# A hybrid trunk block with 16 experts: expert weights read in shorter runs, and the attention bias built from a repeated table on another queue

## The chip, the cores and the metric

The kernel runs on one core of one Trainium2 chip. The core has five engines with queues of their own: PE (TensorE, matrix products), DVE (VectorE), ACT (ScalarE), POOL (GpSimd) and SP (SyncE, which here only issues DMAs). They run beside each other and wait for each other through semaphores. Sixteen DMA engines move data between the chip's memory (HBM) and the on-chip SBUF. PE writes its results to PSUM.

The metric is the device time of one execution in microseconds; less is better.

## The reference

One layer over 512 tokens of width 1024, in fp32: a mixer of three branches with gates, then a mixture of 16 experts, and a final norm.

```python
def hybrid_mixer(xn, ...):
    proj = xn @ w_in                       # q k v u sv xg xr and three gates
    a_out = chunked_rel_attention(q, k, v, rel_bias)
    b_out = chunked_spatial_gating(u, sv, sgu_norm_g, sgu_w, sgu_b)
    c_out = jax.nn.gelu(xg) * rg_lru(causal_depthwise_conv(xr, conv_w, conv_b), ...)
    gates = jax.nn.sigmoid(gl.reshape(b, s, N_BRANCH, D_MODEL) + b_gate)
    merged = gates[:, :, 0] * (a_out @ w_branch[0]) + ...   # three branches
    return merged @ w_out

# in chunked_rel_attention
    rel = jnp.clip(q_pos[:, None] - k_pos[None, :], -REL_CLIP, REL_CLIP) + REL_CLIP
    bias = rel_bias.astype(jnp.float32)[:, rel]             # 8 heads, 257 distances

def hierarchical_moe(x, ...):              # top 2 of the 4 experts of one group
    for e in range(N_EXPERTS):
        h = jax.nn.silu(xt @ w_gate[e]) * (xt @ w_up[e])
        y = y + combine[:, e:e + 1] * (h @ w_down[e])

x = x + hybrid_mixer(rms_norm(x, norm1_g[l]), ...)
x = x + hierarchical_moe(rms_norm(x, norm2_g[l]), ...)
return rms_norm(x, final_norm_g)
```

## The kernel before

**Split products.** Every large product is made of three: each fp32 operand is split into a high part (ACT, a copy that rounds) and a low part (the difference, made by POOL or DVE), and `three` (L946 to L948) multiplies high by high, high by low and low by high. All weights come in blocks of 512 KB (128 partitions x 1024). SP loads a block into `raw`, ACT makes `w_hi` (`split_hi`, L331; L338 in the loops), and then `split_lo` makes `w_lo`: POOL (L343) for all blocks of the first half, DVE (L349) for those of the expert loops. Four slots hold the split parts, so the high part of block b waits until PE is done with block b - 4, and SP's load of block b waits for the low part of block b - 4 (`lo_wait`).

**The stages.** (1) x is squared (ACT), normed (DVE, L1284), turned by PE and split into `xn_hi` (ACT) and `xn_lo` (DVE, L1274). (2) Blocks 0 to 3 give sv, blocks 4 to 7 give v (`rows_block`, 24 products each, 128 x 512). (3) Four rounds of five column blocks, blocks 8 on, with attention, the gating and the recurrence between them. (4) Gates and branch products, then `w_out`. (5) x2 is normed (DVE, L1520), turned, routed. (6) The experts: tiles of 128 token slots, 16 of them in this run, each with 12 blocks: 8 of gate and up, and 4 of the down weights of the tile before. x of a tile is loaded from `slots`, turned (L1170) and split; the hidden values are made by DVE (`hidden`, L1669), turned (L1177) and split. SP loads a block into one of two sets of 12 buffers, `even_buf` and `odd_buf`, once the low part of the block that was there two tiles before is made. (7) Every token gathers its two results, and the final norm ends the kernel.

**Where the expert weights lie.** The product sums over the rows of a weight matrix in steps of 128. Before, row 8p + k (4p + k for the down weights) goes to partition p, so that a block reads 4 KB in one run in each partition; to match, DVE writes the normed x2 (L1520) and the hidden values (L1669) with their columns in another order, in strides of 128 numbers.

**The bias table.** Attention adds a bias that depends on the distance alone. ACT loads `rel_bias` (8 heads x 257) into 8 partitions of `probs`, DVE fills up the last value (L1263), ACT writes the table of 8 x 384 to DRAM (`toep`, L646), and SP reads it back into `bias`, every partition starting one number later (L410). The distance then runs backwards, so DVE reads `bias` backwards (L1350). POOL masks the bias after the low part of block 8 (L540).

**Order on POOL's queue** at the start: four small powers (L529), the low parts of blocks 0 to 2, a memset of a buffer that SP then stores as zeros (L534), the low parts of blocks 3 to 8, the mask of the bias, and on.

Of the kernel before, what the change touches and what calls it, by code (L numbers as in the profile page):

```python
# [22 lines left out]
F32 = mybir.dt.float32  # L23
# [7 lines left out]
P = 128  # L31
# [63 lines left out]
def build(nc, a, out):  # L95

    slots = nc.dram_tensor("slots", [SLOT_TILES * P, D], F32, kind="Internal").ap()
    toep = nc.dram_tensor("toep", [HEADS, 3 * P], F32, kind="Internal").ap()
# [7 lines left out]
    with ctx:  # L106
# [40 lines left out]
        with ExitStack() as s1:  # L147
# [14 lines left out]
            xrT = sb(s1, "xrT", [P, CONV + 4 + TOK])  # L162
# [6 lines left out]
            sb(s1, "pad_b1", [P, AREA_B - (NT * AW + 4 * P + 4 * P + AW + 2 * NPAIR * P + CONV + 4 + 7 * TOK)])  # L169
# [6 lines left out]
        with ExitStack() as s2:  # L176
# [15 lines left out]
            sb(s2, "to_line", [P, 8])  # L192
# [32 lines left out]
        def y_hi(t):  # L225
# [10 lines left out]
            "g1_in chan_in diag_in sgu_in relb_in toep_filled toep_out bias_in bias_done route_in g2_in "  # L236
# [126 lines left out]
        def _(sp):  # L363
# [154 lines left out]
        def _(pool):  # L518
# [114 lines left out]
        def _(act):  # L633

            act.dma_start(g1_rows[:, :], a["norm1_g"][0:1, :].broadcast_to([P, D])).then_inc(S["g1_in"], 16)
            act.dma_start(probs[0:HEADS, 0, 0:2 * CLIP + 1], a["rel_bias"][0]).then_inc(S["relb_in"], 16)
# [79 lines left out]
            for j in range(NPAIR):  # L716
                for r in range(PER_PAIR):
# [6 lines left out]
                    if r == KK:  # L724
# [3 lines left out]
                        take(b - 1, xrT[:, CONV - 1:CONV - 1 + TOK], ACT.Copy)  # L728
# [87 lines left out]
            for b in range(B_OUT + AHEAD, B_EXP):  # L816
                split_hi(b)
                if b == B_OUT + AHEAD:
# [4 lines left out]
                    act.dma_start(router_w[:, :, 0:NG], a["router_grp_w"][0].rearrange("(p k) n -> p k n", p=P))\  # L823
# [940 lines left out]
```

## Time and profile before

| | us |
|---|---|
| median of 3 runs (lowest, highest) | 874.33 (873.91, 878.39) |
| the profiled execution | 874.33 |
| its span, first to last instruction | 872.6 |
| PE busy | 802.7 (92%) |
| DVE busy | 505.6 (58%) |
| ACT busy | 448.7 (51%) |
| POOL busy | 217.7 (25%) |
| mean granted clock of PE, as a share of full speed | 0.964 |

A profile's page shows the busy time of each engine, the chain of work that ended last, and groups of instructions by line. Busy times of PE are modelled: products overlap, so the step from one start to the next tells what a product costs. Timelines and stretches are counted in us from the start of the span, 1.7 us of the execution lie outside it.

### The profile page before, as it was taken

To read this page: it belongs to the slowest core of one execution; us is meant where nothing else is said; L and a number is where in the kernel's file an instruction comes from. 1 tells how busy PE (TensorE), PEld (TensorE's weight loads), DVE (VectorE), ACT (ScalarE), POOL (GpSimd) and SP (SyncE) were. 2 spreads that over 40 slices of the span, in tenths; PEclk is the share of its full clock that TensorE was granted. 3 is DMA by queue.
4 is the path that set the end of the run, shared out by engine and by line. 5 is a ranking of instruction groups with operands and counts; after the bars stand their busy time and mean duration, and the time that the engine had idled before them with its cause. 6 is when DMAs were issued, how large, how long until landed. Compare 5 with 4: busy or idle time off the path is not lost.

```text
span 872.6 us, 10602 instructions
## 1 busy us (share of the span) xinstructions
PE 802.7 (92%) x3635; PEld 631.5 (72%) x3635; DVE 505.6 (58%) x649; ACT 448.7 (51%) x580; POOL 217.7 (25%) x126
## 2 busy tenths in 40 slices
PE   4999999999989999999999966899999999999970
PEld 3887666676756888888887766688787788877750
DVE  6613647657472231213032345689998999988965
ACT  5344536454642232323222231688788887887842
POOL 5554323222232344444442334000000000000013
PEclk9999999999989999999999976899999999999995
DMA  9565351512120353333339265899999999975945
GB/s 308 175 242 195 118 193 49 194 51 70 49 73 28 94 190 100 96 97 97 97 97 305 86 225 206 314 391 396 412 396 391 412 391 415 387 306 180 375 148 213
DMA packets 102056, 186.76 MB, mean 214 GB/s; under 512 B 9148, under 2 KB 61956, under 8 KB 102020
## 3 DMA queue, kind: packets, MB, share of 16 engines
q1 hardware_dynamic: 94580, 167.82, 53.4%
q10 hardware_dynamic: 5136, 10.08, 3.1%
q0 software_dynamic: 2304, 8.39, 2.6%
q8 instruction: 22, 0.36, 0.2%
q14 instruction: 14, 0.11, 0.0%
HBM read 158.99 MB, written 27.28 MB: 213 GB/s over the span
## 4 chain that ended last, share of the span: by engine, by line
PE 78%; DVE 7%; issue 4%; ACT 4%; ACTq 2%; POOL 2%; DMA 2%; DVEq 0%; SPq 0%
PE ps L946 23%; PE ps L948 22%; PE ps L947 22%; PE ps L1029 2%; PE ps L1009 2%; PE ps L1170 2%; PE ps L1018 1%; DVE w_lo L349 1%; POOL w_lo L343 1%; ACTq L827 1%; PE ps L1118 1%; ACT w_hi L338 1%; DVE rgate L1401 1%; PE ps L1177 1%; DMA x<-in_x 1%
## 5 line engine op out<-in xcount | busy, mean ns | idle before, releaser
L343 POOL TENSOR_TENSOR w_lo<-raw,w_hi 128x1024 fp32r<-128x1024 f32 x72 | 176.0, 2448 | 291.2 <-ACT w_hi L331 291.2
L331 ACT ACTIVATE w_hi<-raw 128x1024 fp32r<-128x1024 f32 x73 | 76.7, 1056 | 169.5 <-PE ps L948 155.1
L946 PE MATMUL ps<-xn_hi,w_hi 128*128 128x512 f32 x352 | 143.8, 409 | 0.0
L948 PE MATMUL ps<-xn_hi,w_lo 128*128 128x512 f32 x352 | 137.4, 390 | 0.0
L947 PE MATMUL ps<-xn_lo,w_hi 128*128 128x512 f32 x352 | 137.3, 390 | 0.0
L946 PE MATMUL ps<-w_hi,xT_hi 128*128 128x512 f32 x256 | 105.7, 413 | 9.4 <-DVE xT_lo L1654 6.8
L948 PE MATMUL ps<-w_hi,xT_lo 128*128 128x512 f32 x256 | 102.7, 401 | 0.0
L947 PE MATMUL ps<-w_lo,xT_hi 128*128 128x512 f32 x256 | 102.4, 400 | 0.0
L946 PEld LDWEIGHTS ps<-xn_hi,w_hi 128*128 128x128 f32 x352 | 66.1, 188 | 26.8 <-issue 13.8
L613 POOL DMA_INDIRECT raw_mg<-slots,slot_idx x7 | 6.9, 986 | 304.7 <-ACTq L929 297.1
L948 PEld LDWEIGHTS ps<-xn_hi,w_lo 128*128 128x128 f32 x352 | 66.1, 188 | 14.4
L947 PEld LDWEIGHTS ps<-xn_lo,w_hi 128*128 128x128 f32 x352 | 66.2, 188 | 13.1 <-issue 1.0
L349 DVE TENSOR_TENSOR w_lo<-raw_mg,w_hi 128x1024 fp32r<-128x1024 f32 x57 | 68.0, 1222 | 4.9 <-ACT w_hi L338 2.4
L946 PEld LDWEIGHTS ps<-w_hi,xT_hi 128*128 128x128 f32 x256 | 49.2, 192 | 25.6 <-DVE w_lo L349 8.1
L1464 DVE SCALAR_TENSOR_TENSOR macc<-raw,ps 128x512 f32<-128x512 f32 x16 | 11.0, 688 | 96.5 <-PE ps L948 96.3
L338 ACT ACTIVATE w_hi<-raw_mg 128x1024 fp32r<-128x1024 f32 x57 | 59.7, 1057 | 12.0 <-PE ps L948 12.0
L349 DVE TENSOR_TENSOR w_lo<-raw,w_hi 128x1024 fp32r<-128x1024 f32 x43 | 51.3, 1221 | 11.2 <-ACT w_hi L338 11.1
L948 PEld LDWEIGHTS ps<-w_hi,xT_lo 128*128 128x128 f32 x256 | 49.0, 191 | 11.7
L947 PEld LDWEIGHTS ps<-w_lo,xT_hi 128*128 128x128 f32 x256 | 49.4, 193 | 10.4
L946 PE MATMUL ps<-w_hi,hT_hi 128*128 128x512 f32 x128 | 52.4, 410 | 2.9 <-DVE hT_lo L1661 2.9
L338 ACT ACTIVATE w_hi<-raw 128x1024 fp32r<-128x1024 f32 x43 | 44.0, 1055 | 15.6 <-PE ps L948 15.6
L948 PE MATMUL ps<-w_hi,hT_lo 128*128 128x512 f32 x128 | 51.0, 398 | 0.0
(260 smaller groups left out, 1466.1 us busy)
## 6 DMA issues: line engine op xcount, KB each, us to landing
raw<-in_w_in SPq DMA_DIRECT2D x52, 512.0 KB, 3.8
raw_mg<-in_exp_w_down SPq DMA_DIRECT2D x36, 512.0 KB, 7.6
raw<-in_exp_w_gate SPq DMA_DIRECT2D x28, 512.0 KB, 8.9
raw_a<-in_exp_w_gate SPq DMA_DIRECT2D x27, 512.0 KB, 8.6
raw_c<-in_exp_w_up SPq DMA_DIRECT2D x27, 512.0 KB, 7.4
slots<-raw SPq DMA_DIRECT2D x24, 512.0 KB, 6.4
raw_mg<-in_exp_w_up SPq DMA_DIRECT2D x21, 512.0 KB, 8.3
raw<-in_exp_w_up SPq DMA_DIRECT2D x16, 512.0 KB, 7.9
```

Of the source, the lines that this page charges most:

```text
L331: nc.scalar.activation(w_hi[:, b % HI_SLOTS, :], raw_buf(b), ACT.Copy)\
L338: nc.scalar.activation(w_hi[:, (8 + r) % HI_SLOTS, :], buf, ACT.Copy).then_inc(S["hi_act"], 1)
L343: eng.tensor_tensor(w_lo[:, b % HI_SLOTS, :], raw_buf(b), w_hi[:, b % HI_SLOTS, :].bitcast(F32), ALU.subtract)\
L349: eng.tensor_tensor(w_lo[:, (8 + r) % HI_SLOTS, :], place(at, r)[0], w_hi[:, (8 + r) % HI_SLOTS, :].bitcast(F32), ALU.subtract)\
L827: act.dma_start(router_b[:, 0:NG], a["router_grp_b"][0:1, :].broadcast_to([P, NG]))\
L946: pe.matmul(dst, hi_l, hi_r, start=start, stop=False)
L947: pe.matmul(dst, hi_l, lo_r, start=False, stop=False)
L948: return pe.matmul(dst, lo_l, hi_r, start=False, stop=stop)
L1009: pe.matmul(ps[:, 4 + n % 2, 0:(i + 1) * P], qT[hp, jp % 2, i * P:(i + 1) * P], kT[hp, jp % 2, 0:(i + 1) * P], start=True, stop=True).then ...
L1029: mm = pe.matmul(ps[DH * h:DH * (h + 1), 7, i * P:(i + 1) * P], v_rows[:, kt, (2 * jp + h) * DH:(2 * jp + h + 1) * DH], probsT[:, kt * P:( ...
L1170: mm = pe.transpose(ps[:, 3 + k // 4, (k % 4) * P:(k % 4 + 1) * P], rows[:, k * P:(k + 1) * P], ident[:, :])
L1464: dve.scalar_tensor_tensor(out=macc[:, 1, :], in0=gate_buf[:, g % 3, :], scalar=1.0, in1=ps[:, 2 + c, :], op0=ALU.add, op1=ALU.mult)\
```

## The change

The change has five parts.

1. **Bias table.** `toep` becomes 8 x 128 x 384: the table of a head stands there 128 times. DVE copies it, the distances turned round, from row 1 of `probs` to row 0, after the fourth `xn_lo`. POOL, not ACT, writes it, waits for it, and issues the read into `bias`, which was SP's. The mask of the bias moves from behind block 8 to behind block 4. `bias` now runs forwards.
2. **Expert weights.** Row 128k + p goes to partition p. A block is two runs of 2 KB in each partition (`rows2`). The four down blocks of a tile each hold one half of the columns and two steps of the sum, where each held all columns and one step.
3. **DVE.** x2 and the hidden values are written in their own order. The router's weights are loaded to match.
4. **Start.** The first `xn_lo` moves ahead of the fourth norm; ACT no longer waits for the table.
5. **Pads.** `xrT` loses 5 numbers, and `to_line`, 8 numbers wide, goes.

```diff
-    toep = nc.dram_tensor("toep", [HEADS, 3 * P], F32, kind="Internal").ap()
+    toep = nc.dram_tensor("toep", [HEADS, P, 3 * P], F32, kind="Internal").ap()
-            xrT = sb(s1, "xrT", [P, CONV + 4 + TOK])
+            xrT = sb(s1, "xrT", [P, CONV - 1 + TOK])
-            sb(s2, "to_line", [P, 8])
...
-                sp.dma_start(bufs[r], src).then_inc(sems[r], 16)
+                sp.dma_start(bufs[r].rearrange("p (k n) -> p k n", k=2), src).then_inc(sems[r], 16)
...
-                    return w_g[e].rearrange("(p k) n -> p (k n)", k=KD)[:, 1024 * r:1024 * (r + 1)]
+                    return rows2(w_g[e], 2 * r, 0)
-                    return w_u[e].rearrange("(p k) n -> p (k n)", k=KD)[:, 1024 * (r - 4):1024 * (r - 3)]
+                    return rows2(w_u[e], 2 * (r - 4), 0)
-                return w_d[before].rearrange("(p k) n -> p (k n)", k=DE // P)[:, 1024 * (r - 8):1024 * (r - 7)]
+                return rows2(w_d[before], 2 * (r % 2), 512 * ((r - 8) // 2))
...
-            sp.wait_ge(S["toep_out"], 16)
-            sp.dma_start(bias[:, :, :], bass.AP(toep.tensor, 1, [[1, P], [3 * P, HEADS], [1, 2 * P]]))\
-              .then_inc(S["bias_in"], 16)
...
+            pool.wait_ge(S["toep_rev"], 2)
+            pool.dma_start(toep, probs[0:HEADS, 0, 0:3 * P].unsqueeze(1).to_broadcast([HEADS, P, 3 * P])).then_inc(S["toep_out"], 16)
+            pool.wait_ge(S["toep_out"], 16)
+            pool.dma_start(bias[:, :, :], bass.AP(toep.tensor, P - 1, [[3 * P - 1, P], [3 * P * P, HEADS], [1, 2 * P]]))\
+                .then_inc(S["bias_in"], 16)
+
             pool.memset(gate_buf[:, 0:2, :], 0.0).then_inc(S["zero_done"], 1)
             for b in range(AHEAD, B_PAIR + AHEAD):
                 split_lo(pool, b)
-                if b == B_PAIR:
+                if b == AHEAD + 1:
                     pool.wait_ge(S["bias_in"], 16)
-                    pool.memset(bias[0:CHUNK, :, 0:CHUNK], NEG).then_inc(S["bias_done"], 1)
+                    pool.memset(bias[0:CHUNK, :, 3 * CHUNK:4 * CHUNK], NEG).then_inc(S["bias_done"], 1)
...
-            act.wait_ge(S["toep_filled"], 1)
-            act.dma_start(toep, probs[0:HEADS, 0, 0:3 * P]).then_inc(S["toep_out"], 16)
...
-            def up_block(slot, bank, k0):
+            def expert_block(slot, bank, k0, n_k, hi, lo):
                 for kk in range(2):
                     k = k0 + kk
-                    mm = three(ps[:, bank, :], xT_hi[:, k, :], xT_lo[:, k, :],
+                    mm = three(ps[:, bank, :], hi[:, k, :], lo[:, k, :],
...
-            for t in range(NT):
+                if t >= 2:
+                    x_lo(t - 2)
+            for t in range(NT - 2, NT):
                 x_lo(t)
+            dve.wait_ge(S["relb_in"], 16)
+            dve.tensor_copy(probs[0:HEADS, 0, 0:P - 1],
+                            probs[0:HEADS, 1, 2 * CLIP:2 * CLIP + 1].to_broadcast([HEADS, P - 1]))\
+               .then_inc(S["toep_rev"], 1)
+            dve.tensor_copy(probs[0:HEADS, 0, P - 1:3 * P], probs[0:HEADS, 1, 2 * CLIP::-1])\
+               .then_inc(S["toep_rev"], 1)
...
-                                              scalar=DH ** -0.5, in1=bias[:, h, near - 1::-1],
+                                              scalar=DH ** -0.5, in1=bias[:, h, 2 * P - near:],
...
-                dve.scalar_tensor_tensor(out=xn2[:, t, :].rearrange("q (k p) -> q p k", k=KD),
-                                         in0=x_rows[:, t, :].rearrange("q (p k) -> q p k", k=KD),
...
+                dve.scalar_tensor_tensor(out=xn2[:, t, :], in0=x_rows[:, t, :], scalar=stat[:, 5, t:t + 1],
+                                         in1=g2_rows[:, :], op0=ALU.mult, op1=ALU.mult)\
...
-                dve.tensor_tensor(hid[:, :].rearrange("q (k p) -> q p k", k=DE // P),
...
+                dve.tensor_tensor(hid[:, :], silu[:, :], ps[:, 1, :], ALU.mult).then_inc(S["hid_done"], 1)
```

On POOL's queue, at the start of the program, before the change; L343 is a low part, L534 the memset for the zeros, L540 the mask of the bias:

```order
L343 TENSOR_TENSOR w_lo<-raw,w_hi 128x1024 [waits hi_act] x3
L534 MEMSET raw 128x1024
L343 TENSOR_TENSOR w_lo<-raw,w_hi 128x1024 [waits hi_act] x6
L540 MEMSET bias 64x8x64 [waits bias_in]
L543 AFFINE_SELECT sgu_wT<-sgu_wT 128x512 [waits sguT_done]
```

And now; a low part is L342 there, the memset L537, the mask L543:

```order
L342 TENSOR_TENSOR w_lo<-raw,w_hi 128x1024 [waits hi_act] x3
L532 DMA toep<-probs 1024x1x384 [waits toep_rev]
L534 DMA bias<-toep 128x8x256 [waits toep_out]
L537 MEMSET raw 128x1024
L342 TENSOR_TENSOR w_lo<-raw,w_hi 128x1024 [waits hi_act] x2
L543 MEMSET bias 64x8x64 [waits bias_in]
L546 AFFINE_SELECT sgu_wT<-sgu_wT 128x512 [waits sguT_done]
L342 TENSOR_TENSOR w_lo<-raw,w_hi 128x1024 [waits hi_act] x6
```

Two transfers, each behind a wait, now stand between the low part of block 2 and that of block 3, and the wait for the bias stands four blocks earlier.

On DVE's queue, in the same stretch, before (L1263 fills the table, L1284 is a norm, L1274 an `xn_lo`):

```order
L1263 COPY probs<-probs 8x127 [waits relb_in]
L1269 TENSOR_SCALAR stat<-stat 128x1 [waits x0_sq_done,g1_in]
L1269 TENSOR_SCALAR stat<-stat 128x1 [waits x0_sq_done]
L1284 SCALAR_TENSOR_TENSOR x<-x,stat,g_rows 128x1024 [waits x0_rstd]
L1269 TENSOR_SCALAR stat<-stat 128x1 [waits x0_sq_done]
L1284 SCALAR_TENSOR_TENSOR x<-x,stat,g_rows 128x1024 [waits x0_rstd]
L1269 TENSOR_SCALAR stat<-stat 128x1 [waits x0_sq_done]
L1284 SCALAR_TENSOR_TENSOR x<-x,stat,g_rows 128x1024 [waits x0_rstd] x2
L1274 TENSOR_TENSOR xn_lo<-ps,xn_hi 128x8x128 [waits xn_hi_done] x4
L1291 COPY par<-ps 128x56 [waits sguT_ps]
```

And now, from the third norm on (L1272 is a norm, L1262 an `xn_lo`, L1281 and L1284 write the table):

```order
L1272 SCALAR_TENSOR_TENSOR x<-x,stat,g_rows 128x1024 [waits x0_rstd]
L1262 TENSOR_TENSOR xn_lo<-ps,xn_hi 128x8x128 [waits xn_hi_done]
L1272 SCALAR_TENSOR_TENSOR x<-x,stat,g_rows 128x1024 [waits x0_rstd]
L1262 TENSOR_TENSOR xn_lo<-ps,xn_hi 128x8x128 [waits xn_hi_done] x3
L1281 COPY probs<-probs 8x127 [waits relb_in]
L1284 COPY probs<-probs 8x257
L1287 COPY par<-ps 128x56 [waits sguT_ps]
```

The work on the table went from the front of DVE's queue to behind the last `xn_lo`, and one `xn_lo` stands ahead of the last norm.

## Rows read from the trace of the kernel before

**Rows 1.** Chain of waits by engine; a stretch: busy, clock, DMA share, GB/s.

```profile
PE 78%; DVE 7%; issue 4%; ACT 4%; ACTq 2%; POOL 2%; DMA 2%; DVEq 0%; SPq 0%
...
640.00:680.00 40.00, 39.73 (x186) 31.97 (x185) 36.56 (x33) 32.66 (x37) 0.00 (x0) 1.00 1.02 402
```

**Rows 2.** Timeline of POOL: start, length, engine, line, operation, output<-input.

```profile
13.56 8.06 POOL L343 TENSOR_TENSOR w_lo<-raw,w_hi 128x1024 fp32r<-128x1024 f32 x3
21.55 0.97 POOL L534 MEMSET raw<- 128x1024 f32 x1
27.32 7.11 POOL L343 TENSOR_TENSOR w_lo<-raw,w_hi 128x1024 fp32r<-128x1024 f32 x3 [4.80 <-ACT w_hi L331]
```

**Rows 3.** Timeline of PE: the first products of blocks 2 and 3.

```profile
30.09 0.39 PE L946 MATMUL ps<-w_hi,xn_hi 128*128 128x512 f32 x1
...
35.53 0.39 PE L946 MATMUL ps<-w_hi,xn_hi 128*128 128x512 f32 x1
```

**Rows 4.** DMA issues: KB, us to landing; and landings of L372.

```profile
bias<-toep SPq DMA_DIRECT2D x1, 1024.0 KB, 6.5
...
DMA to landing us min/median/max: 3.3/3.7/10.9
```

**Rows 5.** Timeline of DVE, 5 to 26 us.

```profile
6.31 0.22 DVE L1263 COPY probs<-probs 8x127 f32<-8x127 f32 x1 [4.24 <-DMA probs<-in_rel_bias]
...
10.64 1.28 DVE L1284 SCALAR_TENSOR_TENSOR x<-x,stat,g_rows 128x1024 f32<-128x1024 f32 x1 [0.35 <-POOL stat L529]
...
13.63 3.38 DVE L1284 SCALAR_TENSOR_TENSOR x<-x,stat,g_rows 128x1024 f32<-128x1024 f32 x1 [0.44 <-POOL stat L529]
16.93 4.61 DVE L1274 TENSOR_TENSOR xn_lo<-ps,xn_hi 128x1024 fp32r<-128x1024 f32 x4
```

**Rows 6.** A stretch, columns as in rows 1: 10 to 15 us.

```profile
10.00:15.00 5.00, 4.66 (x24) 4.54 (x24) 4.21 (x6) 4.67 (x8) 4.05 (x4) 1.00 1.05 392
```

**Rows 7.** DMA queues, 13.8 to 14.0 us (q10: ACT's): packets, MB, share.

```profile
q10 hardware_dynamic: 9, 0.01, 17.5%
```

**Rows 8.** Groups of POOL: busy us, mean ns | idle before.

```profile
L586 POOL DMA_INDIRECT slots<-xn,slot_idx x8 | 7.9, 984 | 13.2 <-DVE slot_idx L1624 11.1 <-issue 2.1
```

**Rows 9.** Timeline of PE: first and twelfth product from 541.48 us on.

```profile
541.48 0.79 PE L946 MATMUL ps<-w_hi,xT_hi 128*128 128x512 f32 x1 [3.65 <-DVE xT_lo L1654]
...
546.34 0.63 PE L948 MATMUL ps<-w_hi,xT_lo 128*128 128x512 f32 x1
```

**Rows 10.** Timeline at 509 us: last norm of x2, PE behind it.

```profile
509.27 1.97 DVE L1520 SCALAR_TENSOR_TENSOR xn<-x_rows,stat,g_rows 128x1024 f32<-128x1024 f32 x1 [0.66 <-POOL stat L575]
...
511.31 1.10 PE L1127 MATMUL ps<-ident,xn 128*128 128x128 f32 x8 [2.18 <-DVE xn L1520]
```

**Rows 11.** Groups of DVE: 600 to 760 us, and 60 to 455 us.

```profile
L1669 DVE TENSOR_TENSOR hid<-silu,ps 128x512 f32<-128x512 f32 x9 | 9.9, 1100 | 0.0
...
L1661 DVE TENSOR_TENSOR hT_lo<-ps,hT_hi 128x512 fp32r<-128x512 f32 x9 | 6.2, 684 | 0.0
...
L1350 DVE SCALAR_TENSOR_TENSOR probs<-ps,bias 128x256 f32<-128x256 f32 x16 | 6.8, 423 | 3.6 <-PE ps L1009 3.2
```

**Rows 12.** Timeline of one period of the expert stage, all engines.

```profile
640.09 0.60 PE L1177 MATMUL ps<-ident,hid 128*128 128x128 f32 x4
...
647.35 0.33 SPq L460 DMA_DIRECT2D xn<-slots  x1
...
657.21 0.50 PE L946 MATMUL ps<-w_hi,xT_hi 128*128 128x512 f32 x1 [0.27 <-DVE w_lo L349]
...
658.70 0.60 PE L1177 MATMUL ps<-ident,hid 128*128 128x128 f32 x4
```

**Rows 13.** Timeline of PE at 559 us.

```profile
559.46 0.50 PE L946 MATMUL ps<-w_hi,xT_hi 128*128 128x512 f32 x1 [3.17 <-DVE xT_lo L1654]
```

**Rows 14.** DMA at 560 to 760 us in 40 slices: GB/s.

```profile
GB/s 323 419 410 355 368 419 417 348 394 420 410 410 416 419 384 356 419 414 412 409 419 388 335 419 419 410 397 420 421 351 365 419 415 409 417 419 362 356 406 419
```

**Rows 15.** Landing of the rows of x issued at 647.35 us.

```profile
DMA to landing us min/median/max: 5.7/5.7/5.7
```

More of the change, by code:

```diff
@@ L168, in build @@
             gu = sb(s1, "gu", [P, TOK])
-            sb(s1, "pad_b1", [P, AREA_B - (NT * AW + 4 * P + 4 * P + AW + 2 * NPAIR * P + CONV + 4 + 7 * TOK)])
+            sb(s1, "pad_b1", [P, AREA_B - (NT * AW + 4 * P + 4 * P + AW + 2 * NPAIR * P + CONV - 1 + 7 * TOK)])
             br_hi = sb(s1, "br_hi", [P, 3, NPAIR, TOK], F32R)
@@ L635, in _ @@
             act.dma_start(g1_rows[:, :], a["norm1_g"][0:1, :].broadcast_to([P, D])).then_inc(S["g1_in"], 16)
-            act.dma_start(probs[0:HEADS, 0, 0:2 * CLIP + 1], a["rel_bias"][0]).then_inc(S["relb_in"], 16)
+            act.dma_start(probs[0:HEADS, 1, 0:2 * CLIP + 1], a["rel_bias"][0]).then_inc(S["relb_in"], 16)
             for t in range(NT):
@@ L727, in _ @@
                             act.wait_ge(S["conv_done"], j)
-                        take(b - 1, xrT[:, CONV - 1:CONV - 1 + TOK], ACT.Copy)
+                        take(b - 1, xrT[:, CONV - 1:], ACT.Copy)
                     if r == QQ:
@@ L822, in _ @@
                     act.dma_start(g2_rows[:, :], a["norm2_g"][0:1, :].broadcast_to([P, D])).then_inc(S["g2_in"], 16)
-                    act.dma_start(router_w[:, :, 0:NG], a["router_grp_w"][0].rearrange("(p k) n -> p k n", p=P))\
+                    act.dma_start(router_w[:, :, 0:NG], a["router_grp_w"][0].rearrange("(k p) n -> p k n", p=P))\
                        .then_inc(S["route_in"], 16)
-                    act.dma_start(router_w[:, :, NG:], a["router_exp_w"][0].rearrange("(p k) n -> p k n", p=P))\
+                    act.dma_start(router_w[:, :, NG:], a["router_exp_w"][0].rearrange("(k p) n -> p k n", p=P))\
                        .then_inc(S["route_in"], 16)
@@ L1178, in turn_h @@
                 mm.then_inc(S["hT_ps"], 1)
-            def up_block(slot, bank, k0):
+            def expert_block(slot, bank, k0, n_k, hi, lo):
                 for kk in range(2):
                     k = k0 + kk
-                    mm = three(ps[:, bank, :], xT_hi[:, k, :], xT_lo[:, k, :],
+                    mm = three(ps[:, bank, :], hi[:, k, :], lo[:, k, :],
                                w_hi[:, slot, kk * 512:(kk + 1) * 512], w_lo[:, slot, kk * 512:(kk + 1) * 512],
-                               k == 0, k == KD - 1)
-                mm.then_inc(S["w_used"], 1)
-            def down_block(slot, k):
-                for half in range(2):
-                    mm = three(ps[:, 5 + half, :], hT_hi[:, k, :], hT_lo[:, k, :],
-                               w_hi[:, slot, half * 512:(half + 1) * 512],
-                               w_lo[:, slot, half * 512:(half + 1) * 512],
-                               k == 0, k == DE // P - 1)
+                               k == 0, k == n_k - 1)
                 mm.then_inc(S["w_used"], 1)
@@ L1206, in _ @@
                 lo_wait(pe, B_EXP + r)
-                up_block(r % HI_SLOTS, r // 4, 2 * (r % 4))
+                expert_block(r % HI_SLOTS, r // 4, 2 * (r % 4), KD, xT_hi, xT_lo)
             turn_x(x_odd, S["x_odd_in"], 16)
@@ L1226, in tile @@
                     if r < 8:
-                        up_block(slot, r // 4, 2 * (r % 4))
+                        expert_block(slot, r // 4, 2 * (r % 4), KD, xT_hi, xT_lo)
                     else:
-                        down_block(slot, r - 8)
+                        expert_block(slot, 5 + (r - 8) // 2, 2 * (r % 2), DE // P, hT_hi, hT_lo)
             tile(at_odd(0))
@@ L1245, in _ @@
                 lo_wait_loop(pe, tiles, r)
-                down_block((8 + r) % HI_SLOTS, r)
+                expert_block((8 + r) % HI_SLOTS, 5 + r // 2, 2 * (r % 2), DE // P, hT_hi, hT_lo)
         @block.vector
@@ L1348, in bias_and_max @@
                     link(dve.tensor_scalar(dst[:, 0:w - near], ps[:, 4 + buf, 0:w - near], DH ** -0.5,
-                                           bias[:, h, 2 * P - 1:2 * P], ALU.mult, ALU.add))
+                                           bias[:, h, 0:1], ALU.mult, ALU.add))
                 link(dve.scalar_tensor_tensor(out=dst[:, w - near:w], in0=ps[:, 4 + buf, w - near:w],
-                                              scalar=DH ** -0.5, in1=bias[:, h, near - 1::-1],
+                                              scalar=DH ** -0.5, in1=bias[:, h, 2 * P - near:],
                                               op0=ALU.mult, op1=ALU.add))
```

12 lines of the change are left out of this document (1 added, 11 removed).

## The prediction

> **What bounds the kernel now.** I read the page's chain of waits first: PE carries 78% of it, DVE 7%, and every other engine less [rows 1]. The stretches say the same: at 640 to 680 us PE is busy 39.73 of 40 us [rows 1]. So nearly everything that delays PE is added to the end, and what does not delay it costs nothing. The profiled execution took 874.33 us (span 872.6, 1.7 around it); that is also the median of the three runs, so my sum stands on the median.
>
> Two places matter besides. In that same stretch the DMA engines are full too (share 1.02, 402 GB/s) [rows 1]. And in the first 60 us PE lives from hand to mouth on POOL, which makes the low half of every weight block: it needs the low half of block 3 at 35.53 us, and POOL has it by about 29.7 [rows 2, 3].
>
> **The change, part 1: the bias table on POOL's queue.** Before, ACT writes 12 KB of table and SP reads 1 MB of bias back, 6.5 us to landing [rows 4]; nobody waits for either. Now POOL issues both, between the low halves of blocks 2 and 3, and waits for the first to land before it issues the second. Behind that wait stand on POOL the second issue, the memset that SP's zero stores wait for, and the low halves of block 3 onwards; behind those stand PE, and SP's load of block 7. The table is also 128 times larger: 8 x 128 x 384 x 4 B = 1.57 MB, read from the same 8 partitions.
>
> When does POOL get there? It ends the low half of block 2 at 21.6 us [rows 2]. DVE now copies the table after the fourth xn_lo. That ended at 21.5 before [rows 5]; moving the first xn_lo ahead of the last norm takes nothing away, as that norm took 3.38 us instead of 1.28 beside POOL's first low half anyway [rows 5]. Two copies of 8 partitions at about 0.22 each [rows 5] follow: 22.0 us.
>
> How long does the table take? This is the unknown that decides. From below: 1.57 MB at the 392 GB/s of 10 to 15 us, when the queue carried mostly 2 KB rows [rows 6], is 4.0 us. From above: the only transfer of the trace that reads these 8 partitions is the old table. In the 0.2 us from 13.8 to 14.0 us ACT's queue moved 9 packets [rows 7], the eight of 1.5 KB and one more, so 12.3 KB in 0.2 us: 61 GB/s, which makes 25.6 us of 1.57 MB. That is an estimate, and the burst was too short to tell a lasting rate; each engine's share of the DMA work could also be ready ahead. I take 25.6, because it is the row of the same source and the same packet size, and 4.0 is a rate of transfers that touch all 128 partitions. The Trainium skill, "SBUF — State Buffer", section "Door 1: The DMA port swizzle", says that partitions 0 to 7 lie on two of 16 ports of about 27 GB/s each. By it the table would take 29 us, and the whole would come to about 900 us.
>
> The sum, on the clock of the trace: ready 22.0; issue 1.0 (an indirect DMA holds POOL 984 ns [rows 8]); transfer 25.6; fixed part of a landing 2.0 (512 KB land in 3.3 us at the least [rows 4], of which 1.3 are bytes at 392 GB/s). POOL wakes at 50.6. Then the second issue: 1024 pieces where the indirect one has 128, so between 0.98 and eight times that, 7.9; I take 2.0, since a part of the 0.98 is fixed. Memset 0.97 and low half 2.4 [rows 2]: block 3 is ready at 56.0 instead of being wanted at 35.53. **PE stands still for 20.5 us.** Nothing hides it, as the low half of block 3 is the next thing that PE can do. It happens once: after it POOL makes a low half in 2.4 us and PE uses one in 5.44 (24 products from 30.09 to 35.53 [rows 3]). The second wait, for the bias, now behind block 4, ends about 8 us after 50.6 and delays block 5 to some 63 us, which PE wants at 67 or later. SP's load of block 7 waits for block 3, lands 4 us later and is needed four blocks on; the loads of blocks 4 to 6 share the DMA engines with the table, and none of them is wanted before 56 us.
>
> **The clock.** After a wait PE does not resume at full speed: at 541.48 us, behind a wait of 3.65 us, the products follow each other at 0.44 us (the first and the twelfth, 4.86 us apart, stand in [rows 9]) instead of the 0.23 of [rows 3]: the lower of the two levels. Twelve of them at 0.20 us extra are 2.4 us, with the first one's start 2.5. The same after a wait of 20 us is likely: **+2.5** (bounds 0, and 5 if the low level lasts twice as long).
>
> **Part 2: contiguous writes on DVE.** Normalising x2 wrote its output in strides, 1.97 us in the last of four; the same operation in order takes 1.28 [rows 5, 10]. PE waits for that one with nothing else to do (2.18 us [rows 10]), and the others have work beside them: **-0.7**. The gating product (L1669) takes 1100 ns where the contiguous difference of the same size takes 684 [rows 11]. In the steady part nobody waits for it: PE's one gap in a tile ends on the w_lo before 657.21 [rows 12], and that w_lo came late for ACT's hi part, not for DVE, which stood idle. Only at the stage's start does it count, ahead of an xT_lo that PE waits 3.17 us for [rows 13]: **-0.4**. At the end of the kernel PE has other work while it runs.
>
> **Part 3: weights in 2 KB runs.** No issue is added or removed; each of the 192 expert loads has twice the descriptors. A tile moves 6.29 MB of weights and 1.05 MB of rows in and out. At the full 4 KB rate, 419 GB/s in the best slices [rows 14], that is 17.5 us of the 18.6 us period (from 640.09 to 658.70 [rows 12]). At the 392 of 2 KB rows the weights alone take 16.0, the rest 2.5: 18.5 us. So the engines have next to nothing to spare, but still fit. If they fall behind, there is store: the weights have two tiles of buffers, and the rows of x, the tighter case, are issued at 647.35, as soon as PE has turned the rows before, land 5.7 us later and are wanted at the next turn, some 17 us after their issue: 11 us of slack [rows 12, 15]. **0**, with a rival below. The skill's "DMA: Bandwidth & Descriptors", section "Why small descriptors are slow", puts the fixed cost at about three cycles a packet; by that 2 KB runs lose 2%, the rows show 6 to 7%, and the rows decide.
>
> **Part 4: the rest.** Forward instead of backward reading of the bias: 423 ns for 256 columns backward, 684 for 512 forward [rows 11], the same rate and a fixed part: 0. The other order of the down blocks has the same 24 products. In the built program xn, br, xT and raw_c move by 32 bytes for the pads that go; no row shows what that costs, so 0, and rival C bounds it. ACT loses its wait for the table, which cost it nothing. Router weights in another order land while PE has other work.
>
> **Sum.** 874.3 + 20.5 + 2.5 - 0.7 - 0.4 = **896.2 us**.
>
> **The rivals.** *A: the table moves fast, not slower.* If the 8 partitions give the rate of all (4.0 us), block 3 is ready at 34.4, before PE wants it, and the result is 874.3 - 1.1 = 873.2. At half of that rate (8.0 us) it is ready at 38.4: 2.9 us of wait, 876.1. For it: the burst of 9 packets took 17.5% of 16 engines' time over 0.2 us, 62 ns a packet; 1.5 KB in 62 ns is 25 GB/s, what one of 16 engines does at 392 to 419 GB/s in all. Against it: 9 packets cannot show a queue. It decides from a transfer of 5 us on. *B: the expert stage becomes DMA-bound.* If 2 KB runs hold only 360 GB/s there, a tile needs 17.5 + 2.5 = 20.0 us, 1.4 more than now; 11 us of slack last 8 tiles, the five or so left cost 7 us: 903 with the stall, 880 without. Against it: 392 was held over 5 us. *C: PE reads the shifted tiles more slowly.* 1344 products have xn or br as the moving operand; 7 ns each would be 9 us, 906 in all. Nothing in the trace shows it.
>
> **How the numbers follow.** Forecast 0.66, own range 889 to 903 (transfer 20 to 29 us, second issue 1 to 8, clock 0 to 5). A 0.24: 873 to 877. B 0.06, C or something else slower 0.04. As A alone holds more than 0.2, the range reaches over it: 872.5 to 905. Half a percent is 4.4 us, about what a measurement can tell from no change. A falls within it, nearly whole; so faster 0.03, same 0.23, slower 0.74.
>
> **What would show it.** In the changed profile: POOL's low half of block 3 starting near 54 us, PE's longest wait of some 20 us for POOL's w_lo with DMA on toep as the cause on POOL, and products at 0.44 us after it; x2's norms at 1.28; a tile period of 18.6 us with loads landing in 8 to 12 us. A table that lands before 30 us makes the forecast wrong (rival A); a period over 19 us, or ACT waiting for raw, makes it B.

## The result, and the profile after

| | before | changed |
|---|---|---|
| median of 4 runs, us (lowest, highest) | 874.98 (873.91, 878.39) | 904.01 (902.82, 906.14) |
| ratio, 95% interval | | 1.0327 (1.0292 to 1.0363) |
| span of the profiled execution | 872.6 | 900.3 |
| PE busy | 802.7 | 811.4 |
| DVE busy | 505.6 | 488.2 |

The changed kernel is 3.3% slower, 29 us by the medians and 27.7 us between the two profiled spans. The forecast was 896.2 with a range of 872.5 to 905. The largest step happened where it was forecast, and it was 4 us longer. Three others that were not in the sum happened too: 8 us lost by the pads, 4.2 us gained by four waits that went away, and 2.6 us of clock that came back.

The chain of waits of the changed kernel, by engine and by line. DMA had 2% before:

```profile
PE 78%; DVE 6%; DMA 6%; ACT 4%; issue 3%; POOL 1%; ACTq 1%; SPq 0%; DVEq 0%
PE ps L946 23%; PE ps L948 22%; PE ps L947 22%; DMA toep<-probs 4%; PE ps L1029 2%; PE ps L1009 2%; PE ps L1170 1%; PE ps L1018 1%; DVE w_lo L348 1%; PE ps L1118 1%; PE ps L1193 1%; DMA raw<-in_w_in 1%; ACT w_hi L337 1%; DVE rgate L1397 1%; PE ps L1177 1%
```

4% of 900 us is the write of the table. The timeline of POOL, from its third low part on (start, length, then the wait ahead of it in brackets), answers to [rows 2]:

```profile
19.24 2.40 POOL L342 TENSOR_TENSOR w_lo<-raw,w_hi 128x1024 fp32r<-128x1024 f32 x1
22.23 1.34 POOL L532 DMA_DIRECT2D toep<-probs  x1 [0.59 <-DVE probs L1284]
56.13 0.98 POOL L534 DMA_DIRECT2D bias<-toep  x1 [32.56 <-DMA toep<-probs]
57.10 0.97 POOL L537 MEMSET raw<- 128x1024 f32 x1
58.02 4.66 POOL L342 TENSOR_TENSOR w_lo<-raw,w_hi 128x1024 fp32r<-128x1024 f32 x2
```

And the timeline of PE at the same place, which answers to [rows 3]:

```profile
35.36 0.40 PE L948 MATMUL ps<-w_hi,xn_lo 128*128 128x512 f32 x1
60.42 0.80 PE L946 MATMUL ps<-w_hi,xn_hi 128*128 128x512 f32 x1 [24.66 <-POOL w_lo L342]
61.01 0.63 PE L947 MATMUL ps<-w_lo,xn_hi 128*128 128x512 f32 x1
61.44 0.63 PE L948 MATMUL ps<-w_hi,xn_lo 128*128 128x512 f32 x1
```

POOL stands 32.56 us at the table, PE 24.66 us at POOL, and then some 13 products are 0.43 us apart, the lower level of the clock. The DMA queues from 27 to 55 us show who moved (q0 is POOL's; packets, MB, share of 16 engines):

```profile
DMA packets 314, 1.44 MB, mean 51 GB/s; under 512 B 3, under 2 KB 3, under 8 KB 313
...
q0 software_dynamic: 313, 1.42, 47.5%
```

51 GB/s, with next to nothing else on the engines. In the trace's single packets (4608 bytes each, three repeats of a head) the first few took 0.18 us, nearly all later ones 0.69 us, and seven to eight were under way at a time. A DMA engine by itself moves such a packet fast; together they queue for something that they share.

**Where the time went.** PE does the same work in the same order in both traces, so the same product can be looked up in both. Its distance shows what each stretch cost:

| product, us before | us after | distance | gained or lost since the row above |
|---|---|---|---|
| 31.68 (block 2) | 31.62 | -0.1 | |
| 35.53 (block 3, first) | 60.42 | 24.9 | +24.9: the wait for POOL |
| 45.28 (block 4) | 73.25 | 28.0 | +3.1: low clock 2.7, the rest slower products as in the next rows |
| 285.58 | 314.53 | 29.0 | +1.0: slower products, less waits for others |
| 448.55 | 482.30 | 33.8 | +4.8: slower products, 720 of them |
| 475.98 | 509.94 | 34.0 | +0.2 |
| 494.42 | 524.21 | 29.8 | -4.2: four waits for POOL's low parts are gone |
| 511.31 (x2 turned) | 540.40 | 29.1 | -0.7: the last norm of x2 |
| 545.91 (first expert blocks) | 573.47 | 27.6 | -1.5: 1.1 of it low clock behind a wait, for 7 products instead of 12 |
| 565.99 | 591.95 | 26.0 | -1.6: wait 2.83 instead of 3.17, and no low clock behind it (8 products before) |
| 835.56 (last full tile) | 862.82 | 27.3 | +1.3: 0.09 us a tile |

The slower products are plain in a stretch in which PE does nothing but products of 128x512, 600 of them. First the kernel before, then the changed one (timeline of PE, first and last):

```profile
312.55 0.39 PE L947 MATMUL ps<-xn_lo,w_hi 128*128 128x512 f32 x1
...
448.55 0.39 PE L947 MATMUL ps<-xn_lo,w_hi 128*128 128x512 f32 x1
```

```profile
342.30 0.39 PE L947 MATMUL ps<-xn_lo,w_hi 128*128 128x512 f32 x1
...
482.30 0.39 PE L947 MATMUL ps<-xn_lo,w_hi 128*128 128x512 f32 x1
```

136.00 us became 140.00: 0.2267 us a product became 0.2333. That is rival C of the prediction, with its size of 7 ns. (The lengths in the rows are modelled and don't show it; the starts do.)

The four waits that are gone lead back to ACT. The timeline of ACT before the change, at the issues for the router (ACTq rows are issues that hold the engine):

```profile
460.05 0.65 ACTq L823 DMA_DIRECT2D router_w<-in_router_grp_w  x1
460.72 1.01 ACTq L825 DMA_DIRECT2D router_w<-in_router_exp_w  x1
461.77 10.42 ACTq L827 DMA_DIRECT2D router_b<-in_router_grp_b  x1
472.23 1.31 ACTq L829 DMA_DIRECT2D router_b<-in_router_exp_b  x1
473.56 0.76 ACTq L831 DMA_DIRECT2D gf_rows<-in_final_norm_g  x1
474.43 3.90 ACT L331 ACTIVATE w_hi<-raw 128x1024 fp32r<-128x1024 f32 x4 [14.15 <-issue]
```

Behind that POOL makes its four low parts from 475.57 on, back to back, and PE waits for each:

```profile
478.01 0.50 PE L946 MATMUL ps<-w_hi,mg_hi 128*128 128x512 f32 x1 [0.96 <-POOL w_lo L343]
```

Three more such waits of 0.67 or 0.68 us follow, 2.34 us apart, POOL's pace instead of PE's 1.36. After the change the same issues hold ACT for a shorter time:

```profile
495.30 6.36 ACTq L827 DMA_DIRECT2D router_b<-in_router_grp_b  x1
501.69 0.70 ACTq L829 DMA_DIRECT2D router_b<-in_router_exp_b  x1
502.41 0.68 ACTq L831 DMA_DIRECT2D gf_rows<-in_final_norm_g  x1
503.20 2.01 ACT L330 ACTIVATE w_hi<-raw 128x1024 fp32r<-128x1024 f32 x2 [8.99 <-issue]
```

Two things changed that could do this, the order of the router's weights and the length of the runs in which the expert weights come: SP issues the first of those at the same time. The DMA queues in 6 us in which both are busy (q1 is SP's with the weights, q10 ACT's with the router's small pieces; packets, MB, share), in the kernel before at 466 to 472 us:

```profile
q1 hardware_dynamic: 649, 2.38, 97.3%
q10 hardware_dynamic: 647, 0.01, 6.0%
```

And in the changed kernel at 500 to 506 us:

```profile
q1 hardware_dynamic: 1103, 2.13, 97.8%
q10 hardware_dynamic: 1102, 0.03, 12.7%
```

Small pieces and packets of weights go one for one. A packet of weights is mostly 4 KB before and takes 0.16 us; now it is 2 KB and takes 0.08 us. So 108 small pieces a us got through before and 184 now, while their number and sizes are the same in both (1152 of 16 bytes and 1152 of 64). The 2 KB runs of part 2 therefore let ACT go sooner. They need not be the whole reason: ACT was let go when some 750 pieces had gone through before and some 530 now, and the traces do not show what sets that number. No run has one of the two changes without the other.

**The expert stage** held. Its DMA view from 590 to 780 us, which answers to [rows 14]:

```profile
DMA packets 36065, 74.50 MB, mean 392 GB/s; under 512 B 2271, under 2 KB 2271, under 8 KB 36061
...
raw_mg<-in_exp_w_down SPq DMA_DIRECT2D x25, 512.0 KB, 12.1
```

The same kind of load took 7.5 us to landing before and takes 12.1 now, and PE waits for none of them.

### The profile page after: what moved, and what is told of

Read it like the earlier page. It is cut to its first block, busy times and chain, and to the rows that moved or that the text cites. A ratio compares the mean times of both kernels' runs of the same rounds, so it can differ in the third digit from the quotient of the medians.

```text
span 900.3 us, 10613 instructions
## 1 busy us (share of the span) xinstructions
PE 811.4 (90%) x3635; PEld 631.8 (70%) x3635; DVE 488.2 (54%) x650; ACT 449.1 (50%) x580; POOL 220.1 (24%) x128
## 4 chain that ended last, share of the span: by engine, by line
PE 78%; DVE 6%; DMA 6%; ACT 4%; issue 3%; POOL 1%; ACTq 1%; SPq 0%; DVEq 0%
PE ps L946 23%; PE ps L948 22%; PE ps L947 22%; DMA toep<-probs 4%; PE ps L1029 2%; PE ps L1009 2%; PE ps L1170 1%; PE ps L1018 1%; DVE w_lo L348 1%; PE ps L1118 1%; PE ps L1193 1%; DMA raw<-in_w_in 1%; ACT w_hi L337 1%; DVE rgate L1397 1%; PE ps L1177 1%
## 5 line engine op out<-in xcount | busy, mean ns | idle before, releaser
L342 POOL TENSOR_TENSOR w_lo<-raw,w_hi 128x1024 fp32r<-128x1024 f32 x72 | 176.2, 2451 | 285.2 <-ACT w_hi L330 285.2
L946 PEld LDWEIGHTS ps<-xn_hi,w_hi 128*128 128x128 f32 x352 | 66.0, 187 | 28.5 <-issue 13.8
L348 DVE TENSOR_TENSOR w_lo<-raw,w_hi 128x1024 fp32r<-128x1024 f32 x43 | 51.3, 1220 | 13.8 <-ACT w_hi L337 13.8
L947 PE MATMUL ps<-w_lo,hT_hi 128*128 128x512 f32 x128 | 51.4, 402 | 0.0
## 6 DMA issues: line engine op xcount, KB each, us to landing
raw_a<-in_exp_w_gate SPq DMA_DIRECT2D x27, 512.0 KB, 12.1
raw_mg<-in_exp_w_up SPq DMA_DIRECT2D x21, 512.0 KB, 11.3
raw<-in_exp_w_up SPq DMA_DIRECT2D x16, 512.0 KB, 11.4
```

The source lines that it names most:

```text
L342: eng.tensor_tensor(w_lo[:, b % HI_SLOTS, :], raw_buf(b), w_hi[:, b % HI_SLOTS, :].bitcast(F32), ALU.subtract)\
L348: eng.tensor_tensor(w_lo[:, (8 + r) % HI_SLOTS, :], place(at, r)[0], w_hi[:, (8 + r) % HI_SLOTS, :].bitcast(F32), ALU.subtract)\
L946: pe.matmul(dst, hi_l, hi_r, start=start, stop=False)
L947: pe.matmul(dst, hi_l, lo_r, start=False, stop=False)
```

## The experiments

Each kernel was run against the kernel before on the same chip; ratios are to that, with a 95% interval.

**Which part costs what.** Four kernels take the change apart.

The pads alone, out of the kernel before:

```diff
-            xrT = sb(s1, "xrT", [P, CONV + 4 + TOK])
+            xrT = sb(s1, "xrT", [P, CONV - 1 + TOK])
-            sb(s2, "to_line", [P, 8])
```

> The kernel before with the two pads removed (part 5 alone). Theory (line offset): br, xn, xT, hT and the buffers behind them start 32 bytes into a 64-byte line instead of on one, and a product that reads one of them costs 0.2333 us instead of 0.2267, as in the trace of the changed kernel (0.2335 from 24.62 to 35.36 us, 0.2267 before). Laid against each other, the two traces drift apart by 6.5 us between 38 and 475 us this way, give back 4.0 us at 478 to 485 us, where PE before waited for POOL, and drift by 1.2 us more in the expert stage: 875.0 + 3.7 = 878.7 us, and 0.2333 us a product before 475 us. Rival (something else in the change, such as the table's traffic or the later start): 875.0 us and 0.2267 us.

Measured: 884.28 us, ratio 1.0093 (1.0067 to 1.0119). The 600 products take 140.00 us, as in the changed kernel. The cause is right, the size is not: it costs 8 us and not 3.7. The 4 us that I had let POOL give back belong to parts 2 and 3, which this kernel does not have: its issue of the groups' bias holds ACT for 11.33 us and the four waits are there.

The pads alone, put back into the changed kernel (the edit above, turned round):

> The changed kernel with the two pads put back (all parts but 5). Line offset: 0.2267 us a product in the first 475 us, 904.0 - 3.7 = 900.3 us. Rival: 904.0 us, and the products stay at 0.2333.

Measured: 899.44 us, ratio 1.0255 (1.0222 to 1.0287), against 1.0327 with the pads out: 6.3 us less. The 600 products take 136.00 us again, and 14 tiles of the expert stage (first to fifteenth turn of the hidden values) 258.5 us instead of 259.7, as long as before. So the 0.09 us a tile are of the pads, not of the 2 KB runs.

The table alone, in the kernel before (the lines of part 1 of the diff):

> The kernel before with part 1 alone: the large table on POOL's queue, pads, weights and router as before. Theory: 24.9 us of standstill before block 3 and 2.5 us of slow products, nothing given back: 27.4 us above the kernel before, 902.4 us if that is 875.0. Rival (part of the stall is absorbed later by POOL-bound places): under 900 us.

Measured: 902.02 us, ratio 1.0292 (1.0269 to 1.0315), that is 25.6 us (23.5 to 27.6). Its trace puts block 3 at 61.29 us, 25.8 late, and after the low clock everything is 28.0 us late; the expert stage gets 0.6 us back where the first waits fall otherwise. Expected were 27.4 us, which the interval still holds; against the rival, a stall that is partly absorbed later, speaks the trace, which shows no more than those 0.6 us.

Parts 2 and 3 alone, in the kernel before (weights in 2 KB runs, contiguous writes, the router's weights in the matching order):

```diff
-                sp.dma_start(bufs[r], src).then_inc(sems[r], 16)
+                sp.dma_start(bufs[r].rearrange("p (k n) -> p k n", k=2), src).then_inc(sems[r], 16)
...
-                    act.dma_start(router_w[:, :, 0:NG], a["router_grp_w"][0].rearrange("(p k) n -> p k n", p=P))\
+                    act.dma_start(router_w[:, :, 0:NG], a["router_grp_w"][0].rearrange("(k p) n -> p k n", p=P))\
```

> The kernel before with parts 2 and 3 alone: expert weights in 2 KB runs, x2 and the hidden values written in their own order, table and pads as before. Theory: the last norm of x2 0.7 us sooner, the first hidden values of the expert stage 0.4 us sooner, weights still ahead of the products: 873.9 us, tile period 18.6 us, landings of the expert weights near 12 us instead of 8 because the DMA engines are full. Rival B of the prediction (2 KB runs make the stage DMA-bound): tile period above 18.8 us and 878 us or more. Weaker rival: the 0.08 us by which each tile of the changed kernel is longer belongs to the 2 KB runs, not to the pads: 875.1 us.

Measured: 871.27 us, ratio 0.9938 (0.9914 to 0.9963), so 5.4 us less where 1.1 were expected. The rest is the hold on ACT: in its trace the issue of the groups' bias holds it for 6.67 us, and the four waits are gone. From 468 to 474 us 1158 small pieces go beside 1155 packets of weights, as in the changed kernel.

All parts but the table and the pads:

> The changed kernel with the old table path and the pads put back: what is left is the contiguous writes, the 2 KB runs and the first xn_lo ahead of the last norm. If the table and the line offset are the whole of the loss, this is 1 to 3 us below the kernel before: 872 to 874 us. If 2 KB runs cost something, 875 or more.

Measured: 870.41 us, ratio 0.9931 (0.9903 to 0.9959), somewhat below what was expected, for the same reason. 14 expert tiles take 258.45 us against 258.49 before: 2 KB runs cost nothing in the expert stage. The first `xn_lo` ahead of the last norm adds nothing that can be told from the kernel above.

The parts add up: 25.6 for the table, 8.1 for the pads, -6.0 for the rest, 27.7 us; the whole change measures 28.6 (25.6 to 31.8).

**Why the table is slow.** Four kernels change only how it is read or when it is waited for. In the first two, `rel_bias` is loaded several times over and DVE copies 32 or all 128 partitions at once, so that the write can start from other partitions:

```diff
-            pool.dma_start(toep, probs[0:HEADS, 0, 0:3 * P].unsqueeze(1).to_broadcast([HEADS, P, 3 * P])).then_inc(S["toep_out"], 16)
+            pool.dma_start(toep, probs[0:4 * HEADS:4, 0, 0:3 * P].unsqueeze(1).to_broadcast([HEADS, P, 3 * P])).then_inc(S["toep_out"], 16)
```

> The changed kernel with the 8 heads on partitions 0, 4, ... 28 instead of 0 to 7 (rel_bias is loaded four times over, DVE copies 32 partitions at once); the same 1.57 MB, packets and queue. Theory (port): the source partitions set the rate. In the changed kernel's trace the first packets of the table took 180 ns and all later ones 694, 1.57 MB in 30.5 us or 51.5 GB/s. If groups of four partitions have a port each, 8 ports give four times the rate, 7.6 us and 2 fixed: POOL wakes at 33, block 3 is ready at 37.5, PE stands still for 2 us, 878 to 880 us in all. Rival (POOL's software queue, or the writes to the chip's memory, set the rate): 33 us to landing and 904 us.

Measured: 879.37 us, ratio 1.0061 (1.0037 to 1.0084). With the heads 16 partitions apart (`probs[0:16 * HEADS:16, ...]`):

> The same with the heads on partitions 0, 16, ... 112. If every group of four partitions has its own port: 7.6 us, as with step 4, 878 to 880 us. If partitions 32 apart share one (0 and 32, 16 and 48, 64 and 96, 80 and 112), there are four ports: 15.2 us and 2 fixed, POOL wakes at 40.5, block 3 is ready at 44.9, PE stands still for 9.3 us: 888 to 890 us. Queue or writes: 904 us.

Measured: 891.11 us, ratio 1.0199 (1.0172 to 1.0226). From all partitions, with `probs[:, 0, 0:3 * P]` eight times each:

> The changed kernel with the table read from all 128 partitions, 8 repeats of a head from each of 16 partitions; same bytes, same result. Port: 1.57 MB at some 390 GB/s is 4 us, 6 to landing; block 3 is ready at 34, before PE wants it: no wait, 904.0 - 24.9 - 2.5 = 876.6 us. Queue or writes: 904 us.

Measured: 876.14 us, ratio 1.0023 (1.0005 to 1.0042). The landings of the table, from the view of its line in the changed kernel, with the heads 4 apart, 16 apart and on all partitions:

```profile
DMA to landing us min/median/max: 33.6/33.6/33.6
```

```profile
DMA to landing us min/median/max: 10.8/10.8/10.8
```

```profile
DMA to landing us min/median/max: 19.6/19.6/19.6
```

```profile
DMA to landing us min/median/max: 7.8/7.8/7.8
```

And what PE waited in the kernel with the heads 4 apart and in the one with 16, at its first product of block 3:

```profile
37.85 0.50 PE L946 MATMUL ps<-w_hi,xn_hi 128*128 128x512 f32 x1 [1.88 <-POOL w_lo L342]
```

```profile
47.12 0.79 PE L946 MATMUL ps<-w_hi,xn_hi 128*128 128x512 f32 x1 [9.13 <-POOL w_lo L342]
```

In the first three kernels the same bytes go in the same number of packets of the same size on the same queue, with seven to eight packets under way at a time: from the first packet to the last 30.8, 7.8 and 16.7 us, which are 51, 201 and 94 GB/s (5.2 us and 302 GB/s from all). So neither the queue nor the writes set the rate; the source partitions do. Partitions 0 to 7 give a quarter of the rate of 0, 4, ... 28, and 0, 16, ... 112 give half of it, though these are eight partitions far apart. A packet takes 0.69, 0.18 and 0.37 us. So something is shared by neighbours, and by some of the partitions that are 32 or more apart; which of them, these runs alone do not show. The Trainium skill, "SBUF — State Buffer", section "Door 1: The DMA port swizzle", has it so: a port for each four neighbours, the same one 32 partitions further up, another 64 further up. By that the three have 2, 8 and 4 ports, 25.6, 25.1 and 23.5 GB/s each as measured here. (With 8 ports the packets took no longer than the very first ones do, so there the rate may be that of the DMA engines.) Its figure of 27 gave 29 us of transfer and about 900 us in the prediction; both are nearer than my 25.6 and 896.2.

Where POOL waits is the other half of the question. Here the table is written from 8 partitions at the old place, but waited for behind the low part of block 7:

```diff
             pool.dma_start(toep, ...).then_inc(S["toep_out"], 16)
-            pool.wait_ge(S["toep_out"], 16)
-            pool.dma_start(bias[:, :, :], ...).then_inc(S["bias_in"], 16)
...
+                if b == B_PAIR - 1:
+                    pool.wait_ge(S["toep_out"], 16)
+                    pool.dma_start(bias[:, :, :], ...).then_inc(S["bias_in"], 16)
```

> The changed kernel with the table written from 8 partitions at the same place, but POOL waits for it and issues the read of the bias only behind the low part of block 7, and masks the bias behind that of block 8. Theory (it is the wait on POOL's queue that costs, not the transfer): the table still takes some 33 us to landing, PE's wait of 24.7 us and the slow products behind it are gone: 876.6 us. Rival (the transfer itself holds up the loads of the weights, which write the same partitions): loads of blocks 3 to 7 land several us later than 3.8, PE waits for raw, 880 us or more.

Measured: 887.18 us, ratio 1.0133 (1.0101 to 1.0166). The rival is right in part: with nobody waiting for the table, it is still 11.6 us above the kernel before, where the kernel with the table from all partitions is 2.0 above. Moving the wait leaves 9.6 us of the loss. ACT gets the weights of block 7 very late:

```profile
35.95 1.06 ACT L330 ACTIVATE w_hi<-raw 128x1024 fp32r<-128x1024 f32 x1 [4.54 <-PE ps L951]
56.90 1.06 ACT L330 ACTIVATE w_hi<-raw 128x1024 fp32r<-128x1024 f32 x1 [19.89 <-DMA raw<-in_w_in]
```

The DMA queues of that kernel from 40 to 48 us (q0 carries the table, q1 the weights):

```profile
DMA packets 129, 0.48 MB, mean 61 GB/s; under 512 B 0, under 2 KB 0, under 8 KB 129
...
q0 software_dynamic: 86, 0.40, 46.7%
q1 hardware_dynamic: 43, 0.09, 2.8%
```

For two packets of the table one of weights gets through. The load of block 7 takes 27.3 us to landing and the two behind it 26.6 and 25.4, where 3.7 are usual. The weights' packets themselves take the usual 0.08 us; they wait behind slow ones on the same engines. The Trainium skill, "DMA: Bandwidth & Descriptors", section "Queues, rings and completion order", says that an engine takes turns between its queues at the bounds of packets. The one for one between the router's pieces and the weights above agrees with taking turns, and here too a fast queue is held to the pace of a slow one, with packets of 0.69 us. Why it is two for one here stays open.

PE waits 2.18 us for block 7, and 5.48 us at 88.6 us for a convolution on DVE, with products at the lower clock behind it. The second wait is not for the weights. On ACT the input of the convolution, `xrT`, is written at 72.96 us, but DVE starts on it only at 80.97, and before that stands in four norms (L1332) that waited for POOL. POOL had waited for the bias:

```profile
67.49 0.52 POOL L544 MEMSET bias<- 64x512 f32 x1 [3.75 <-DMA bias<-toep]
```

```profile
73.30 7.74 DVE L1332 SCALAR_TENSOR_TENSOR sv_rows<-sv_rows,stat,sgu_g_sb 128x512 f32<-128x512 f32 x4 [5.88 <-POOL stat L555]
80.97 2.64 DVE L1380 TENSOR_SCALAR conv<-xrT,par 128x512 f32<-128x512 f32 x1
```

So the late weights are the start of it, and the place of the second wait adds to it: the read of the bias is issued behind the low part of block 7, which was itself late. How the 9.6 us split between the two is not shown; a late wait with the table from all partitions was not run.

**What about the pads.** Both pads 64 bytes longer than before:

```diff
-            sb(s1, "pad_b1", [P, AREA_B - (...)])
+            sb(s1, "pad_b1", [P, 16 + AREA_B - (...)])
-            sb(s2, "to_line", [P, 8])
+            sb(s2, "to_line", [P, 24])
```

> The kernel before with both pads 64 bytes longer: br, xn, xT, hT and what stands behind them lie 64 bytes further up, again on a line of 64. If it is the offset within a line that costs (theory): 0.2267 us a product and the time of the kernel before. If any other place of these tiles costs as much as 32 bytes did: 0.2333 us and 8 us more.

Measured: 875.51 us, ratio 1.0003 (0.9992 to 1.0014). The time is what the theory wants, the way there is not. The 600 products take 137.33 us, between the two; block 4 takes 5.60 us, as with the pads out; and 14 expert tiles take 256.6 us, 1.9 less than before. In its trace the first and last of the 600:

```profile
315.92 0.39 PE L947 MATMUL ps<-xn_lo,w_hi 128*128 128x512 f32 x1
...
453.25 0.39 PE L947 MATMUL ps<-xn_lo,w_hi 128*128 128x512 f32 x1
```

So a product of this stretch costs on average 0.2267, 0.2289 or 0.2333 us depending on where its operands lie, but the offset within 64 bytes is not the whole rule. That the time came out as the theory wanted is chance: what the first half loses, the expert stage gives back.

**Is it the hold on ACT?** The six issues two blocks later on ACT's queue, in the kernel before:

```diff
+                if b == B_OUT + AHEAD + 2:
                     act.dma_start(g2_rows[:, :], a["norm2_g"][0:1, :].broadcast_to([P, D])).then_inc(S["g2_in"], 16)
```

> The kernel before; only ACT's six issues of the norm weights and the router's tables stand two weight blocks later on its queue. In the trace of the kernel before these issues hold ACT from 459.7 to 474.3 us (10.4 of it in the one for the groups' bias, behind the router weights in small pieces), the next w_hi comes at 474.43, POOL starts its four low parts at 475.57 and PE waits for each at 478.0 to 485.0, 2.34 us apart instead of 1.36. With the router's weights in the other order (every run that has part 3 of the change) the same issues take 9.2 to 9.9 us and those waits are gone: 4.0 us. Theory (the hold on ACT is the cause): with the issues later the waits go here too, though the weights lie as before: 876.5 or whatever before measures, minus 3 to 4 us. Rival (the waits come from something else that the reordering changed): no difference.

Measured: 874.76 us, ratio 0.9987 (0.9974 to 1.0000): nothing certain. The trace tells why. The issues now hold ACT from 466.4 to 477.7, two blocks' low parts come in time and the next two do not:

```profile
481.33 0.50 PE L947 MATMUL ps<-w_hi,mg_hi 128*128 128x512 f32 x1 [1.46 <-POOL w_lo L343]
483.66 0.50 PE L947 MATMUL ps<-w_hi,mg_hi 128*128 128x512 f32 x1 [0.67 <-POOL w_lo L343]
```

The waits went to the blocks behind the issues, so the hold does cause them, but this kernel removes half of them at most. By the trace it is 2.0 us ahead behind the second block and 1.4 behind the last. The weights of the router lie in the old order here and those of the experts come in 4 KB runs, and still the groups' bias holds ACT for only 6.61 us (9.2 with the issue ahead of it, against 11.4 before and 7.0 in the changed kernel). So the order is not all that decides. A kernel with the order alone or the 2 KB runs alone was not run.

**The change mended.** The table from all partitions, the pads in:

> The changed kernel with its two faults mended and nothing else: the table is read from all 128 partitions, and the pads are back. Theory (the two add up and nothing else costs): the time of the changed kernel with the old table path and the pads, 0.993 of the kernel before, 869 to 871 us if that is 875 to 876.5. Rival (POOL's wait for the table still costs, or the pads hide another loss): 0.998 or more.

Measured: 870.16 us, ratio 0.9944 (0.9928 to 0.9960), as expected. With the small table of the kernel before instead it is 0.9931 (0.9903 to 0.9959); the two can't be told apart, and both beat both kernels.

## Why the prediction was right in sign and place, and where it missed

- **The stall at block 3**: right in place, cause and moment (table issued at 22.23, forecast 22.0), wrong in size: 24.7 instead of 20.5 us. The term that missed is the transfer, forecast at 25.6 us, which took 30.8 from its first packet to its last; with issue and fixed part 28.6 us were forecast and 33.6 measured to landing. The read of the bias held POOL 0.98 us, not 2.0, which took 1 us back. The source of the 25.6 was weak: the packets of 1.5 KB in [rows 7] took 0.07 us each, in step with the 0.18 us that three times as many bytes took where nothing had queued yet, and the 0.2 us tell how their starts were spread. What held the lasting rate down did not show in them. That 61 GB/s came out near the measured 51 was luck; rival A read the same packets the other way, and the ports of the Trainium skill, named beside the sum, came nearer.
- **The clock**: 2.7 us for 2.5 forecast, 13 products at the lower level where 12 were assumed. Not in the sum: the expert stage starts with fewer products at the lower level than before, which gives 1.1 and 1.5 us back. That its waits are shorter is not the reason, as the last section shows.
- **Contiguous writes**: 0.7 for x2 as forecast. The hidden values' product fell from 1100 to 680 ns, and the wait it stood in from 3.17 to 2.83, 0.34 for 0.4.
- **2 KB runs at nothing**: right for the expert stage. Rival B is out: with the pads in, the period of a tile is the same, and slack took up the longer landings. Missed was what the shorter runs do ahead of that stage: the first loads of the experts share the DMA engines with the router's small pieces, and let them through sooner.
- **Part 4, "the rest" at nothing**: wrong twice. The pads cost 8 us; they were rival C, at 0.04 with the right price. And of the router's weights I had asked whether they land in time, not what their issues hold up on ACT: the shorter hold gained 4.2 us, by the 2 KB runs of part 2 at least in part.
- These nearly cancel with the clock's 2.6, and that is luck. The median lies 7.8 us above the forecast: 4.2 of the stall, 8.1 of the pads, -4.2 of the four waits, -2.6 of the clock and 0.7 by which the median of before rose give 6.2, and the rest is within the interval. The own range of the forecast, 889 to 903, was missed by 1 us; the range of 872.5 to 905, which was stretched to take in rival A, held.

## What to carry to other kernels

When a change makes a DMA larger, look at which partitions it reads: eight neighbours gave a sixth of the rate that all 128 gave, and eight at a step of four gave four times as much as the neighbours. Do not let an engine that feeds the bound one wait for such a transfer, and do not take moving the wait for the cure: beside slow packets the weights' loads crawled too. Look at what else is on the DMA engines when many small pieces go out: here they went one for one with the packets of the weights, so shorter runs of the weights let them through sooner. And look up the addresses after every change of a buffer's size: two pads of a few numbers less moved an operand of most products by 32 bytes and cost 0.9%.

## What the runs showed of the hardware

- A 128x512 fp32 product cost 0.2267 us where its operands lay before and 0.2333 with them moved by 32 bytes, both where the moved tile streams (xn, br, 600 products) and where it is the one that is loaded (blocks 4 to 7: 24 products 5.44 or 5.60 us). Moved by 64 bytes it was 0.2289 on average where the tile streams and 0.2333 where it is loaded. Which places are good stays open.
- 128 x 8 pieces of 16 and as many of 64 bytes on ACT's queue held the next issue for 9.6 to 11.3 us beside weights in 4 KB runs (four traces) and 6.2 to 6.8 beside weights in 2 KB runs (nine), with the engine idle behind it. In a fifth trace with 4 KB runs, the issues two blocks later, it was 6.61.
- Two queues with work shared the DMA engines one packet for one: 647 pieces of 64 bytes or less beside 649 packets of weights in 6 us, and 1102 beside 1103 when those were half as long.
- Whether products at the lower clock follow a wait did not go by the length of the wait. The one at the start of the expert stage (before at 559.46 us) had none behind it in the changed kernel (2.83 us) and with the pads alone out (3.1 us), but 8 in the kernel before (3.17 us) and 7 in the one with the pads put back, where it was 2.9 us. What decides it stays open.
